# Sharing the low weight parts of the last projection pieces between VectorE and GpSimd, and moving the first norm's sums behind the second half piece

### What is the reference?

```python
for l in range(DEPTH):
    h = h + 0.5 * swiglu(rms_norm(h, g_ffn1[l]), w1_gate[l], w1_up[l], w1_down[l])
    h = h + hybrid_mixer(rms_norm(h, g_mix[l]), ..., w_in[l], ...)   # proj = u @ w_in
    h = h + 0.5 * swiglu(rms_norm(h, g_ffn2[l]), w2_gate[l], w2_up[l], w2_down[l])
# second block: ada = silu(c) @ ada_w + ada_b; its shifts and scales are used in that block
```

### What does the change do?

GpSimd made both low parts of the last five projection pieces (the fourth to the eighth). It now makes only the second half's; VectorE makes the first half's, for four of the pieces ahead of every second of its eight `ada_add` calls, and for the eighth piece behind all of them. Separately, TensorE now takes the second half of the very first piece before the first norm's sums and the wait for the constants that they need, where it took them before that half.

```diff
@@ GpSimd
             low(0, BASE["w_in"] + 2, (BASE["w_in"] + 2) % RING, 1)
             for piece in range(BASE["w_in"] + 3, BASE["w_out"]):
-                for e in range(2):
-                    low(0, piece, piece % RING, e)
+                low(0, piece, piece % RING, 1)
@@ VectorE
             for n in range(2 * ADA_Q):
+                if n % 2 == 0:
+                    low(0, BASE["w_in"] + 3 + n // 2, (BASE["w_in"] + 3 + n // 2) % RING)
                 ada_add(KT // 2 + n // ADA_Q, n % ADA_Q)
+            low(0, BASE["w_in"] + 7, (BASE["w_in"] + 7) % RING)
@@ TensorE
                         if own and piece == base:
                             if k and e:
                                 ada_sums(0, 24)
-                            elif k == 0 and e == 0:
+                            elif k == 0 and e:
                                 pe.wait_ge(con_in, 16)
                                 norm(0)
```

### Where does the old version spend its time?

The page is one execution under the profiler, slowest core; times in us unless marked ns, Lnnn a source line. Parts: engine busy times, 40 slices in busy tenths (PEclk is TensorE's granted clock), DMA queues, the critical chain, the costliest instruction groups (busy, mean ns, idle before and its releaser), DMA issues.

```text
span 1574.1 us, 22747 instructions
## 1 busy us (share of the span) xinstructions
PE 1456.4 (93%) x8272; PEld 1117.5 (71%) x8272; DVE 1048.2 (67%) x2170; ACT 545.8 (35%) x1128; POOL 565.5 (36%) x382
## 2 busy tenths in 40 slices
PE   8999999999999999999999998988988988788777
PEld 7999997767999999998989985444444443333333
DVE  6655376776733328998976477785858585858556
ACT  5444353363544436443135242221212121212114
POOL 2455428220344441001002234554544444444442
PEclk9999999999999999999999999999999999989999
DMA  9888968997999998999976959999999999999996
GB/s 363 310 331 316 349 218 340 309 326 251 404 381 371 375 377 295 376 393 344 361 286 220 382 223 383 427 427 426 427 427 427 427 426 427 427 427 427 426 428 274
DMA packets 99814, 571.91 MB, mean 363 GB/s; under 512 B 11536, under 2 KB 11664, under 8 KB 50448
## 3 DMA queue, kind: packets, MB, share of 16 engines
q1 hardware_dynamic: 61056, 298.15, 51.4%
q0 software_dynamic: 37520, 268.47, 40.7%
q10 hardware_dynamic: 1152, 4.16, 0.7%
HBM read 569.67 MB, written 135.27 MB: 448 GB/s over the span
## 4 chain that ended last, share of the span: by engine, by line
PE 58%; DMA 24%; DVE 6%; SPq 5%; POOL 3%; issue 2%; ACT 1%; ACTq 0%; POOLq 0%; DVEq 0%
DMA arena<-pairs,eidx 15%; PE ps L2719 12%; PE ps L2104 8%; PE ps L2103 8%; PE ps L2102 8%; DMA ring<-pairs,eidx 6%; PE ps L2495 5%; SPq L655 3%; PE ps L2191 2%; PE ps L2189 2%; PE ps L2190 2%; SPq L654 2%; DMA arena<-in_ada 2%; POOL w_lo L745 2%; PE ps L2511 2%
## 5 line engine op out<-in xcount | busy, mean ns | idle before, releaser
L2719 PE MATMUL ps<-arena 128*128 128x512 f32 x912 | 432.0, 628 | 84.6 <-ACT arena L1240 84.6
L2719 PEld LDWEIGHTS ps<-arena 128*128 128x128 f32 x912 | 178.3, 200 | 324.2 <-issue 206.4
L1956 DVE CUSTOM_DVE_ANT_0 arena<-arena 128x1024 f32<-128x1024 f32 x228 | 275.6, 1225 | 159.1 <-DMA arena<-pairs,eidx 159.0
L810 POOL DMA_INDIRECT arena<-pairs,eidx x227 | 269.9, 1189 | 289.9 <-PE ps L2719 250.6
L745 POOL TENSOR_TENSOR w_lo<-ring,w_hi 128x1024 fp32r<-128x1024 f32 x76 | 207.8, 2736 | 258.0 <-DVE w_lo L1293 174.0
L2102 PE MATMUL ps<-u_hi,w_hi 128*128 128x256 f32 (+1 forms) x912 | 259.4, 284 | 2.4 <-POOL w_lo L745 2.1
L2104 PE MATMUL ps<-u_hi,w_lo 128*128 128x256 f32 (+1 forms) x912 | 259.5, 285 | 0.0
L2103 PE MATMUL ps<-u_lo,w_hi 128*128 128x256 f32 (+1 forms) x912 | 259.2, 284 | 0.0
L830 ACT ACTIVATE w_hi<-ring 128x1024 fp32r<-128x1024 f32 x188 | 197.7, 1056 | 149.7 <-PE ps L2191 71.2
L2102 PEld LDWEIGHTS ps<-u_hi,w_hi 128*128 128x128 f32 x912 | 172.1, 189 | 3.9 <-issue 3.3
L2104 PEld LDWEIGHTS ps<-u_hi,w_lo 128*128 128x128 f32 x912 | 172.3, 189 | 0.0
(11 more groups left out here) (390 smaller groups left out, 2405.8 us busy)
## 6 DMA issues: line engine op xcount, KB each, us to landing
ring<-in_stream SPq DMA_DIRECT2D x121, 1024.0 KB, 7.4
pairs<-in_peer_u SPq DMA_DIRECT2D x128, 512.0 KB, 7.6
pairs<-in_peer_v SPq DMA_DIRECT2D x128, 512.0 KB, 9.3
arena<-in_ada SPq DMA_DIRECT2D x32, 768.0 KB, 6.7
arena<-in_stream SPq DMA_DIRECT2D x8, 1024.0 KB, 10.3
arena<-pairs,eidx POOLq DMA_INDIRECT x227, 17.8
h<-in_x_t SPq DMA_DIRECT2D x2, 544.0 KB, 4.9
ring<-in_stream SPq DMA_DIRECT2D x2, 512.0 KB, 7.1
```

The source lines that it names most:

```text
L810: pool.indirect_dma_start(slot_of(n), None, pairs, own).then_inc(landing(n)[0], 16)
L1956: dve.tensor_tensor_reduce(row, row, hf[:, n % HEAD_ROWS // TOPK, :], 1.0, 0.0, ALU.mult, ALU.add, dots[:, n % HEAD_ROWS:n % HEAD_ROWS + 1 ...
L2719: mm = pe.matmul(ps[:, Y_BANKS[j // TOPK] + half, :], diag[:, n % DIAGS, :], slot_of(n)[:, D + half * 512:D + half * 512 + 512], start=(hd ...
```

### What were the times without the change?

| what | value |
|---|---|
| time, median of 3 runs | 1574.37 us (1574.11 to 1575.26) |
| the profiled execution's own time | 1576.16 us |
| its span in the trace | 1574.1 us |
| TensorE matmuls busy | 1456.4 us, 93% |
| VectorE busy | 1048.2 us, 67% |
| GpSimd busy | 565.5 us, 36% |
| one low part on GpSimd (line 745), mean | 2736 ns, 76 of them |
| one low part on VectorE (line 1293), mean | 1261 ns, 71 of them |
| one `ada_add` on VectorE (line 1359), mean | 2062 ns, 32 of them |
| granted TensorE clock, mean | 0.979 |

### What was expected?

TensorE is nearly always busy, so only its gaps and what they start can move the end. From 1574.4 us, minus 1.1 at the start, plus 4.5 for the late projection, gives 1577.8 us, between 1574.2 and 1580.6.

### Faster or slower?

Change in run time: +0.48%.

The changed kernel takes 1582.61 us (median of 6, 1581.42 to 1583.26) and the kernel before, measured with it, 1574.43 us: 8.2 us slower, a ratio of 1.0048 with a 95% interval of 1.0036 to 1.0059. The profiled executions stand 6.6 us apart (spans 1574.1 and 1580.7 us), since that of the kernel before, at 1576.16 us, was 1.7 us above its median.

The account below looks back on a forecast made before the run.

Parts of the forecast that it names:

- the direction: Whole kernel: slower, 1577.8 us against 1574.4; slower by over 0.2% had a chance of 0.53.
- the place of the last wait: Input projection: the eighth piece's low part, behind the last addition ending at 272.3 us, lets that piece start at 273.5.
- the term of the projection, 4.5 us: Input projection: the last two half pieces, at 4.2 us each, end near 281.8 us, 4.5 late.
- the delay survives to the end: Second feed-forward: it waits for additions behind the delayed load and copies, so a delay of 4.5 to 6 us survives.
- the gain of 1.1 us at the start: First norm: the second half piece fills TensorE's 1.07 us wait for constants; raw pieces hide the later norm; gain 1.1 us.
- The way to the other side: No slowdown: GpSimd releases the ring sooner, transfers come sooner, VectorE is never late; 1571.2 us. Faster by over 0.2%: 0.09.
- both gaps: TensorE's waits: 1.07 us for constants before the first norm's sums, 2.1 us for GpSimd's low parts in the input projection.

### Why was the prediction wrong?

**The main cause.** A piece's low part is what rounding leaves of its weights, and TensorE can't begin the piece without it. VectorE made the projection's low parts in an order in which they stand behind additions (of the second block's product) that wait for transfers of their own. TensorE then waited 7.5 us for them instead of 2.1 us for GpSimd, and the load and the table copies behind the projection went out at 277.1 instead of 269.7 us. The kernel went from 1574.4 to 1582.6 us. With the same split, and only the last three low parts put two additions sooner in VectorE's program, the waits were gone and it took 1571.45 us. "PSUM — Partial Sum Buffer" of the Trainium skill (Engine vs sequencer instructions) calls the queues of ScalarE, VectorE and GpSimd strict FIFO. The trace agrees: a low part whose input was ready at 243.4 us began at 252.2, as the addition ahead of it ended.

**Right: the direction and the place of the last wait.** The prediction was 1577.8 us, 3.4 above the kernel before, between 1574.2 and 1580.6; the measured time is 8.2 above. The prediction followed the eighth piece's low part behind the last addition and put it at 272.3 us, and the load that waits for GpSimd's part at 276. They came at 273.4 and 277.1.

**Wrong: the term of the projection, 4.5 us, was 7.4.** The sum had the eighth piece start at 273.5 us and TensorE reach the end at 281.8. It started at 274.65 and ended at 284.7. Two things make up the 2.9 us.

- The transfer of the last addition, 1.15 us. The sum took its issue from the kernel before, at 263.87 us, when the seventh piece is split. But the change puts the seventh piece's low part behind an addition as well: VectorE made it at 261.15 us, GpSimd the second half from 262.51 to 264.91, and the transfer went out at 265.31, 1.4 us later (it then landed 0.3 us faster). With just the eighth piece's low part put ahead, the seventh's still came late, the projection ended 2.6 us later than in the kernel before, and the kernel took 1579.19 us. TensorE also waited 2.80 us for the sixth piece, which the sum didn't have either. In this execution that wait has no share in the end of the projection: TensorE then waited another 1.14 us for the seventh piece, whose low part hung on VectorE's additions alone.
- The clock, 1.7 us, which the sum put at nothing. After the wait of 3.57 us the granted clock stood at 0.59 and 0.55, and the last two half pieces took 10.0 us, where two took 8.4 before. The matmuls had their full speed again from 277.8 us on. The clock fell behind the wait of 2.80 us too, to 0.65, and the sixth piece took about 1.5 us longer for it, an estimate from its 7.8 us against 6.3 at full clock; the seventh's wait took that up as well.

**Right: the delay survives to the end, though it was larger than foreseen.** The mixer's output product began 5.7 us late and the second feed-forward 5.3 us late, against 4.5 to 6 foreseen (the sum took the 4.5); the sums over the gathered rows began 6.2 us late. Two paths carry it, and each suffices for a loss of this size. With the copies held back to 277.1 us in the kernel before, and TensorE on time, the kernel took 1582.7 us; TensorE then stood 6.3 us before the second feed-forward and ran at 0.50 of its clock for 6 us behind that wait. Neither happened in the changed kernel, where TensorE came late itself. With the copies sent early but TensorE late, it took 1581.1 us. In the profiled pair the delay is 6.6 us; the rest of the 8.2 is that the profiled execution of the kernel before was 1.7 us above its median.

**Wrong: the gain of 1.1 us at the start.** The prediction said that the pieces behind the later norm would hide it. The wait of 1.07 us for the constants did vanish, but a new one of 0.7 us for GpSimd's low parts appeared in the first feed-forward, which ended only 0.5 us sooner. With the sums moved alone the kernel took 1574.53 us, not to be told from the kernel before (ratio 1.0005, 0.9991 to 1.0018).

**The way to the other side was real, but not in this order.** It held that both gaps vanish and the time is 1571.2 us. That needs VectorE never to be late. With the low parts ahead of the additions the kernel took 1571.45 us, by the ratio 3.0 us faster than the kernel before (0.8 to 5.0). That the two numbers are so close is in part luck: of the 1.1 us that it counted at the start, the first feed-forward of that run gave back 0.35, while the projection's end came 3.6 us sooner, more than the 3.2 counted in all.

### What carries over to other kernels?

Before work is moved to an engine that has time left, look at what stands ahead of it in that engine's program: an engine that waits for a transfer is idle but not free. Put what another engine waits for ahead of the first instruction that waits for a transfer, as soon as its own input is ready, and list every such place, not only the last. Where a semaphore also lets a load go, follow the queue behind that load: here it started 7.4 us late, and 120 us later, at the next stage, 5.3 us of that were left.

### What did the runs show of the hardware?

- A wait costs more than its length: after 6.3 us without a matmul TensorE was granted 0.50 of its full clock for about 6 us, which added 2.9 us. After 2.80 and 3.57 us it fell as well, to 0.65 and 0.59. The waits of 0.6 us of the kernel before left it at 1.00. Length alone doesn't decide it: in the run with only the eighth piece's low part ahead, a wait of 2.3 us left it at 1.00 from 253 to 259 us, a second one of the same length, at 261.4 us, was followed by matmuls of 0.63 instead of 0.39 us, and a stretch from 372 to 378 us had 0.54 with no wait over 0.62 us. What sets this off stays open.
- GpSimd and VectorE slow each other. GpSimd's low parts took a median of 3.71 us (2.38 to 3.89) in the projection before, where they ran beside the additions, and 2.39 us in the changed kernel, where four of its last five stood nearly alone. The additions' median fell from 2.99 to 1.83 us. "SBUF — State Buffer" of the Trainium skill (SBUF: two separate sides) says that a VectorE operation with two inputs in SBUF and a GpSimd operation that reads SBUF hold a shared pair of ports one at a time. This case's durations, longer on both sides where the two overlap, agree. The relief brought nothing, as the additions waited for transfers anyway (14.5 us before, 15.5 after).
